# Mixed rows that stay in SBUF across three stages of a hybrid decoder layer, in three of six arms

## What was changed

In the arms a, b and c (`keeps_y`) one tile `y`, 128 partitions x 8 W elements, lives across all three stages. The first stage computes z in its first four tiles, the attention writes the last four, and the last stage reads it as `mix` (by rows: `y_flat`). Its room comes out of `left`, the tile for split weights of the first stage: as many of its last units as `y` takes (`left_low`) lie where `y` does later. z is now W columns wide instead of W rounded up to 64. The stores, the loads and their waits are left out. The other three arms are built as before.

```diff
+        self.w_kept = -(-self.w // P) * P if self.w <= 2 * P else self.w
+        self.keeps_y = tag in ("a", "b", "c")
...
         with ExitStack() as first:
-            left = Pool(nc, first, arm.tag + "g").sb("left", [P, NL - KEPT, 2, KT, P], F32R)
-        q, z, q_sq = (m_.sb(n, [P, GH, QW]) for n in ("q", "z", "q_sq"))
+            borrowed = KT * arm.w_kept // D if arm.keeps_y else 0
+            left = Pool(nc, first, arm.tag + "g").sb("left", [P, 2 * (NL - KEPT) - borrowed, KT, P], F32R)
+        if arm.keeps_y:
+            y_mixed = y_kept[:, 0:KT * W].rearrange("p (k n) -> p k n", n=W)
+        q, q_sq = (m_.sb(n, [P, GH, QW]) for n in ("q", "q_sq"))
+        z, wanted = (y_mixed[:, 0:GH], slice(QW - W, QW)) if arm.keeps_y else (m_.sb("z", [P, GH, QW])[:], slice(0, QW))
...
-            return kept[:, i, part] if i < KEPT else left[:, i - KEPT, part]
+            if i < KEPT:
+                return kept[:, i, part]
+            n = 2 * (NL - 1 - i) + 1 - part
+            if n < borrowed:
+                return left_low[:, n]
+            return left[:, n - borrowed]
...
             sp.wait_ge(out_ok, sum(len(out_lanes(s)) for s in OUT_STEPS))
-            sp.dma_start(y_t[0:GH].rearrange("t p k -> p t k"), z[:, :, QW - W:]).then_inc(y_stored, 16)
+            if not arm.keeps_y:
+                sp.dma_start(y_t[0:GH].rearrange("t p k -> p t k"), z[:, :, QW - W:]).then_inc(y_stored, 16)
...
-            sp.wait_ge(y_stored, 16)
+            if not arm.keeps_y:
+                sp.wait_ge(y_stored, 16)
...
-            for p in range(PAIRS):
-                sp.wait_ge(y_ok, p + 1)
-                sp.dma_start(y_t[GH + p], y[:, p, QW - W:]).then_inc(stored, 16)
-            sp.wait_ge(stored, 16 * PAIRS)
+            if not arm.keeps_y:
+                for p in range(PAIRS):
+                    sp.wait_ge(y_ok, p + 1)
+                    sp.dma_start(y_t[GH + p], y[:, p, QW - W:]).then_inc(stored, 16)
+                sp.wait_ge(stored, 16 * PAIRS)
...
-                nc.vector.scalar_tensor_tensor(out=y[:, p], in0=o[:, p], scalar=norm_pair[:, p:p + 1], in1=rstd[:, p],
+                to, cols_ = (y_kept[:, (GH + p) * W:(GH + p + 1) * W], slice(QW - W, QW)) if arm.keeps_y else (y[:, p], slice(0, QW))
+                nc.vector.scalar_tensor_tensor(out=to, in0=o[:, p, cols_], scalar=norm_pair[:, p:p + 1], in1=rstd[:, p, cols_],
...
+            dve.wait_ge(y_ok, PAIRS)
...
-        mix, h = m_.sb("mix", [P, KT, W]), m_.sb("h", [P, KT, W])
+        mix = y_kept[:, 0:KT * W].rearrange("p (k n) -> p k n", n=W) if arm.keeps_y else m_.sb("mix", [P, KT, W])
+        h = m_.sb("h", [P, KT, W])
...
-            for half, ks in enumerate(HALVES):
-                sp.dma_start(y_raw[:, ks], y_t[ks].rearrange("k p n -> p k n")).then_inc(y_in[half], 16)
+            if not arm.keeps_y:
+                for half, ks in enumerate(HALVES):
+                    sp.dma_start(y_raw[:, ks], y_t[ks].rearrange("k p n -> p k n")).then_inc(y_in[half], 16)
...
-                act.wait_ge(y_in[half], 16)
+                if not arm.keeps_y:
+                    act.wait_ge(y_in[half], 16)
```

More of the change, by code:

```diff
@@ L119, in project_and_delta @@
 def project_and_delta(nc, arm, h0, pre_w, ident_d, w_in, conv_w_d, pick_d, a_log, dt_bias, norm_w_d, eye_d, half_tri_d,
-                      half_later_d, half_cum_d, half_eye_d, half_ones_d, proj, proj_q, u_d, m_d, t_d, tt_d, y_t, raw, u, w_sb):
+                      half_later_d, half_cum_d, half_eye_d, half_ones_d, proj, proj_q, u_d, m_d, t_d, tt_d, y_t, raw, u, w_sb, y_kept, left_low):
     NT, ROWS, W, QW, HEAD, tile_rows = arm.nt, arm.rows, arm.w, arm.made, arm.head, arm.tile_rows
@@ L1070, in evacuate_short @@
                 elif kind == "z":
-                    nc.scalar.activation(z[:, i], src[:, 0:QW], ACT.Silu).then_inc(evac_ok, 1)
+                    nc.scalar.activation(z[:, i], src[:, wanted], ACT.Silu).then_inc(evac_ok, 1)
                     act.wait_ge(evac_ok, NBK * NL + n + 1)
@@ L1309, in _ @@
                         to = q_sum[:, 0:wide(n)] if n < GH else z[:, i] if n <= LAST_Z else out[:, n % OS, 0:QW]
-                        nc.vector.tensor_tensor(to, bank("Q", n)[:, 0:wide(n)], set_b[:, n % 2, 0:wide(n)], ALU.add)\
+                        own = wanted if GH <= n <= LAST_Z else slice(0, wide(n))
+                        nc.vector.tensor_tensor(to, bank("Q", n)[:, own], set_b[:, n % 2, own], ALU.add)\
                           .then_inc(bank_use("Q", n)[0], 1)
@@ L1528, in _ @@
                         rows, win = out_rows(grp, section), out_cols(section)[1]
+                        if arm.keeps_y:
+                            unused = max(0, QW - W - win.start)
+                            rows = slice(rows.start + unused, rows.stop)
+                            win = slice(win.start + unused - (QW - W), win.stop - (QW - W))
                         nc.vector.scalar_tensor_tensor(
@@ L1802, in _, with stick_breaking @@
                     last.then_inc(ot_ps, 1)
-def stick_breaking(nc, arm, u_d, proj_q, w_sb, norm_pair_d, ident_d, head_ones_d, strict_d, y_t, raw, u, w_next):
+def stick_breaking(nc, arm, u_d, proj_q, w_sb, norm_pair_d, ident_d, head_ones_d, strict_d, y_t, raw, u, w_next, y_kept):
     KEY_BLOCKS, NT, W, QW, Q_TILES, HEAD = arm.key_blocks, arm.nt, arm.w, arm.qw, arm.q_tiles, arm.head
@@ L2271, in _, with out_and_ffn @@
                 nc.tensor.matmul(sums[p], head_ones[:], sq[:, p], start=True, stop=True).then_inc(sum_ok, 1)
-def out_and_ffn(nc, arm, y_t, x_t, w_units, post_w, pre_w, ones_d, conv_w_d, conv_b_d, ffn_post_w, out_t, stored, raw):
+def out_and_ffn(nc, arm, y_t, x_t, w_units, post_w, pre_w, ones_d, conv_w_d, conv_b_d, ffn_post_w, out_t, stored, raw, y_kept):
     OWN, W = arm.own, arm.w
@@ L2566, in _ @@
             for half in range(2):
-                pe.wait_ge(y_in[half], 16)
+                if not arm.keeps_y:
+                    pe.wait_ge(y_in[half], 16)
                 keep_busy(nc, b_sum[:, 0:P], zeros[:], 3)
@@ L2612, in _, with out_and_ffn_rows @@
             sums(2, KT - 1, OWN)
-def out_and_ffn_rows(nc, arm, y_t, h0, w_units, w_rows, post_v, pre_v, ident_d, conv_w_d, conv_b_d, ffn_v, out_r, stored, raw):
+def out_and_ffn_rows(nc, arm, y_t, h0, w_units, w_rows, post_v, pre_v, ident_d, conv_w_d, conv_b_d, ffn_v, out_r, stored, raw, y_kept):
     KC = 3
@@ L2635, in out_and_ffn_rows @@
         row_hi, row_lo = m_.sb("row_hi", [P, RG, D], F32R), m_.sb("row_lo", [P, RG, D], F32R)
-        y_flat = m_.sb("y_flat", [P, KT * W])
-        y_raw, hw = y_flat[:].rearrange("p (k n) -> p k n", n=W), y_flat[:].rearrange("p (r d) -> p r d", d=D)
+        y_flat = y_kept[:, 0:KT * W] if arm.keeps_y else m_.sb("y_flat", [P, KT * W])[:]
+        y_raw, hw = y_flat.rearrange("p (k n) -> p k n", n=W), y_flat.rearrange("p (r d) -> p r d", d=D)
         u_hi, u_lo = m_.sb("u_hi", [P, KT, W], F32R), m_.sb("u_lo", [P, KT, W], F32R)
@@ L2707, in load_w @@
                 sp.dma_start(w_raw(n), src).then_inc(w_in[n % RAW], 16)
-            for e, ks in enumerate(HALVES):
-                sp.dma_start(y_raw[:, ks], y_t[ks].rearrange("k p n -> p k n")).then_inc(y_in[e], 16)
+            if not arm.keeps_y:
+                for e, ks in enumerate(HALVES):
+                    sp.dma_start(y_raw[:, ks], y_t[ks].rearrange("k p n -> p k n")).then_inc(y_in[e], 16)
             for n in range(2, KT):
@@ L2800, in _ @@
             for e, ks in enumerate(HALVES):
-                act.wait_ge(y_in[e], 16)
+                if not arm.keeps_y:
+                    act.wait_ge(y_in[e], 16)
                 nc.scalar.copy(y_hi[:, ks], y_raw[:, ks]).then_inc(yh_ok, 1)
@@ L3003, in layer @@
             raw = Pool(nc, across, arm.tag + "x").sb("raw", [P, 2, D])
+            y_kept, left_low = None, None
+            if arm.keeps_y:
+                with ExitStack() as early:
+                    left_low = Pool(nc, early, arm.tag + "x").sb("left_low", [P, KT * arm.w_kept // D, KT, P], F32R)
+                y_kept = Pool(nc, across, arm.tag + "x").sb("y", [P, KT * arm.w_kept])
             with ExitStack() as first_two:
@@ L3006, in layer @@
                 run_stage(nc, project_and_delta, arm, h0, pre_w, ident_d, w_in, conv_w, pick, a_log, dt_bias, gdn_norm_w, eye, half_tri,
-                          half_later, half_cum, half_eye, half_ones, proj, proj_q, u_d, m_blocks, inverse, inverse_t, y_t, raw, u, w_sb)
+                          half_later, half_cum, half_eye, half_ones, proj, proj_q, u_d, m_blocks, inverse, inverse_t, y_t, raw, u, w_sb, y_kept, left_low)
                 w_next = w_rows if arm.by_rows else w_units.rearrange("n p k m -> n p (k m)")
-                run_stage(nc, stick_breaking, arm, u_d, proj_q, w_sb, sb_norm_pair, ident_d, head_ones, strict, y_t, raw, u, w_next)
+                run_stage(nc, stick_breaking, arm, u_d, proj_q, w_sb, sb_norm_pair, ident_d, head_ones, strict, y_t, raw, u, w_next, y_kept)
             if arm.by_rows:
```

(4 more changed lines are left out.)

## The computation

```python
def reference(x, ...):
    ...
        u = rmsnorm(h, attn_pre_norm[l])
        q_g, k_g, v_g, a_g, b_g, z_g, q_s, k_s, v_s = jnp.split(u @ w_in[l], split_idx, axis=-1)
        y_g = gated_deltanet(q_g, k_g, v_g, a_g, b_g, z_g, ...)
        y_s = stick_breaking(q_s, k_s, v_s, sb_norm_w[l])
        mix = jnp.concatenate([y_g, y_s], axis=-1) @ w_out[l]
        h = h + rmsnorm(mix, attn_post_norm[l])
        f = conv_glu_ffn(rmsnorm(h, ffn_pre_norm[l]), w_ffn_up[l], ffn_conv_w[l], ffn_conv_b[l], w_ffn_down[l])
        h = h + rmsnorm(f, ffn_post_norm[l])
```

## Baseline

| | us |
|---|---|
| median of 3 runs (lowest, highest) | 932.89 (929.62, 954.56) |
| the profiled execution, its own time | 929.96 |
| its span on the slowest core (core 2, 242 rows) | 927.5 |
| TensorE busy in that span | 835.9 (90%) |
| VectorE / ScalarE / GpSimd busy | 564.1 / 489.1 / 311.2 |
| HBM read / written by this core | 86.39 MB / 20.74 MB |

### Profiler output for the unedited kernel

The page is one execution under the profiler, slowest core; times in us unless marked ns, Lnnn a source line. Parts: engine busy times, 40 slices in busy tenths (PEclk is TensorE's granted clock), DMA queues, the critical chain, the costliest instruction groups (busy, mean ns, idle before and its releaser), DMA issues. The chain is left out here.

```text
span 927.5 us, 17768 instructions; the slowest of 8 cores (872.4 to 927.5 us)
## 1 busy us (share of the span) xinstructions
PE 835.9 (90%) x6734; PEld 742.2 (80%) x6734; DVE 564.1 (61%) x990; ACT 489.1 (53%) x942; POOL 311.2 (34%) x436
## 2 busy tenths in 40 slices
PE   3999999899898889858999999999769999999993
PEld 3888889888897778637878877878459999999993
DVE  4655589769956953423554354545644799998432
ACT  5778655775579446423332232323366766666431
POOL 2536434425466532210343133232300345444001
PEclk9899999999999999969999999999879999999997
DMA  7667794653435534105124040000066267665631
GB/s 253 171 148 153 146 187 108 137 162 89 139 77 149 124 80 91 43 22 168 53 85 138 1 132 14 1 1 1 1 229 205 69 183 202 187 203 170 207 102 45
DMA packets 100922, 108.34 MB, mean 117 GB/s; under 512 B 31051, under 2 KB 84811, under 8 KB 100833
## 3 DMA queue, kind: packets, MB, share of 16 engines
q1 hardware_dynamic: 100833, 107.16, 42.6%
HBM read 86.39 MB, written 20.74 MB: 116 GB/s over the span
## 5 line engine op out<-in xcount | busy, mean ns | idle before, releaser
L1553 PE MATMUL bg_ring<-bx_u,bg_kept 128*128 128x388 f32 (+6 forms) x728 | 121.7, 321 | 3.3 <-DVE bg_out L1285 3.3
L2550 PE MATMUL bf_b_acc<-bf_u_hi,bf_w_hi 128*128 128x244 f32 x416 | 116.6, 280 | 0.0
L2550 PE MATMUL bf_b_acc<-bf_u_hi,bf_w_lo 128*128 128x244 f32 x416 | 114.7, 276 | 0.0
L2550 PE MATMUL bf_b_acc<-bf_u_lo,bf_w_hi 128*128 128x244 f32 x416 | 114.3, 275 | 0.0
L1553 PEld LDWEIGHTS bg_ring<-bx_u,bg_kept 128*128 128x128 f32 (+1 forms) x728 | 104.9, 188 | 11.6 <-DVE bg_out L1285 4.2
L2013 POOL TENSOR_TENSOR bs_a_row<-bs_a_row,bs_c_row 128x768 f32<-128x768 f32 (+2 forms) x40 | 56.7, 1417 | 135.0 <-DVE bs_c_row L2110 135.0
L1553 PE MATMUL bg_ring<-bx_u,bg_left 128*128 128x388 f32 (+2 forms) x600 | 99.6, 323 | 2.2 <-DVE bg_out L1285 2.1
L1553 PEld LDWEIGHTS bg_ring<-bx_u,bg_left 128*128 128x128 f32 x600 | 94.4, 190 | 4.0 <-DVE bg_out L1285 2.8
L1285 DVE SCALAR_TENSOR_TENSOR bg_out<-bg_ring,bg_conv_w,bg_out 128x384 f32<-128x384 f32 (+2 forms) x120 | 68.1, 567 | 32.6 <-ACT bg_out L1055 29.5
L2550 PEld LDWEIGHTS bf_b_acc<-bf_u_lo,bf_w_hi 128*128 128x128 f32 x416 | 78.9, 190 | 0.1
L2550 PEld LDWEIGHTS bf_b_acc<-bf_u_hi,bf_w_hi 128*128 128x128 f32 x416 | 78.5, 189 | 0.1
(11 more groups left out here) (271 smaller groups left out, 1990.5 us busy)
## 6 DMA issues: line engine op xcount, KB each, us to landing
bx_raw<-w_units SPq DMA_DIRECT2D x34, 512.0 KB, 4.5
bf_w_more<-w_units SPq DMA_DIRECT2D x34, 512.0 KB, 4.4
bu_d<-bx_u SPq DMA_DIRECT2D x16, 512.0 KB, 7.4
bg_region<-bproj SPq DMA_DIRECT2D x26, 256.0 KB, 4.6
bx_raw<-w_in SPq DMA_DIRECT2D x12, 512.0 KB, 3.9
bx_u<-bu_d SPq DMA_DIRECT2D x4, 1536.0 KB, 8.8
bx_raw<-h SPq DMA_DIRECT2D x10, 512.0 KB, 4.8
bproj<-bg_out SPq DMA_DIRECT2D x24, 192.0 KB, 3.4
```

What stands on the lines that cost most here:

```text
L1553: last = nc.tensor.matmul(to, weights(tile, wt)[:, k, 0:m], u[:, p, b % 2, k, cols], start=(j == 0), stop=(j == len(parts) - 1))
L2550: last = nc.tensor.matmul(result(r)[:, 0:n], w[:, s, k], right(k, v), start=(first and i == 0), stop=(final and i == len(parts) - 1))
```

## Timing with the edit

Change in run time: -0.76%.

The changed kernel took 927.72 us (median of 20 runs, 922.15 to 957.07), the kernel before 935.76 us (20 runs, 929.62 to 977.05). The ratio is 0.9924, with a 95% interval of 0.9906 to 0.9942: 0.76% faster, 7.1 us of 935.76, inside 2%.

A forecast was written before the change was run, and what follows sets the result against it. The 242-row arm's core, TensorE busy 90% of its span, bounds the kernel. Savings of 3.8 + 2.4 + 1.8 = 8.0 us, taken as 8 to 9 us off 932.9 us, gave 924.0 us, range 917 to 931.

The forecast's parts named there:

- Only the slowest core counts, and the others are floors: Whole program: ends with the 242-row arm's core, 927.5 us; 126-row cores (919.0 us at most) and 302-row core (912.6) are floors.
- The store of z, 3.8 us: First stage border: the store of z, landing after 3.8 us, goes with its wait, saving about 3.8 us.
- The attention's last store, 2.4 us: Second stage border: the last of four stores, landing about 2.4 us after issue, goes, saving 2.4 us.
- An earlier first output matmul, 1.8 us: Start of last stage: with rows in place, the first output matmul starts about 1.8 us earlier.
- An earlier weight stream, "some tenths" at most: Last stage: weight stream starts two issues earlier and shares queues with 1 MB less, hiding at most some tenths more.
- The sum, 8.0 us: Span of the 242-row arm's core: 3.8 + 2.4 + 1.8 = 8.0 us less, to about 919.5 us.
- The time, 924.0 us: Whole kernel: median 932.9 us less 8 to 9 us, some lost again when another core is last; 1% less.
- The clock as the way to slower: Slowest core: shorter pauses cost its clock lead (0.968 to 0.945), adding 22 us, about 944 us; slower by over 2%: 0.04.

## Looking back

### Why the prediction was right, and the step that failed

The main cause of the measured outcome (ratio 0.9924, interval 0.9906 to 0.9942) is that the slowest core, the one of the 242-row arm, no longer waits at its two borders of stages for stores of rows that the next stages read on the same core. On one chip its span fell from 930.6 to 924.1 us (medians). With the store at the first border put back alone it was 927.8 us, with the stores and loads of the second put back alone 927.6 us. At one clock (an estimate by a straight line of span against granted clock) the whole change takes 6.5 us off, and the two halves cost 4.1 and 3.0 us when they come back. With all of them put back, and only the new place in SBUF kept, the gain was gone: 1.0037 of the kernel before (1.0011 to 1.0063).

**Only the slowest core counts, and the others are floors.** Right. With the change in the 242-row arm alone the time was 0.9939 of the kernel before (0.9907 to 0.9971). The untouched 302-row core stayed at 913 us (912.9 and 913.4 on one chip), but its runs reach 920 to 928 us, and in 4 of 29 executions of the whole change it was the last, as the prediction had allowed for. That may be a part of why the core's 6.5 us became 6 us of time.

**The store of z, 3.8 us.** Right: the first stage no longer waits for it. In the traces the pause between VectorE's last z and the attention's first instruction went from 5.79 to 1.82 us (3.97). Put back alone it cost the core 3.7 us.

**The attention's last store, 2.4 us.** Right, in the same way. That pause went from 3.58 to 1.14 us (2.44). The Trainium skill, page "SBUF — State Buffer", section "The DMA setup-cost knee", says that every transfer pays about 2 us however small it is. Worked out from that page's fit, an estimate, a store of 122 KB would take 2.3 us and one of 488 KB 3.1 us. The trace agrees for the first, with 2.4 us; the second took 3.8 us, and there the measurement decides.

**An earlier first output matmul, 1.8 us.** This step failed. It had the first output matmul start as soon as two weight tiles and the first half of the rows are split. ScalarE and VectorE did have the first half of the rows split earlier, at about 685.9 us in place of 687.7, but TensorE was busy with zero matmuls that the kernel issues to keep its clock up: 46 passes, 7.0 us of them, run in order ahead of the first output matmul. In the trace before, the load hid behind them: the first half was split at 687.7 us and the matmul began at 688.25 us. The first output matmul came 7.23 us after the stage's start before and 7.05 us after. Without 18 of the 46 passes it came after 6.22 us, right behind the last that was left. The other traces with all 46 have 7.2 to 8.1 us, so the 0.2 us between before and after lie inside that spread. The prediction took TensorE's start from its operands and left out its own queue.

**An earlier weight stream, "some tenths" at most.** Too small. Without the load ahead of it the fifth weight tile was there earlier: ScalarE rounds it 8.5 us after the stage's start in place of 10.3. ScalarE's queue has that rounding ahead of the first result's square, and TensorE no longer waits 0.85 us for the square. From the first output matmul to the end of the sums of squares the stage is 1.2 us shorter. On the chip where all was compared, putting the load back cost 1.1 us there too (27.23 against 26.13 us). So the last stage gave about 1.2 us, at most 1.4, where 1.8 were forecast, and by another way: that the size came near is luck.

**The sum, 8.0 us.** The four stretches give 7.8 us in the pair of traces. The medians of the span give 6.5 us on the chip where all was compared, the two halves put back one by one 7.2 us.

**The time, 924.0 us.** Measured 927.72 us, inside the range of 917 to 931. The drop was about right (8.9 us forecast; 8.0 us by the medians, 7.1 us by the ratio). The base was not: it was the median of three runs, 932.89 us, and over 20 runs the kernel before takes 935.76 us. That is 2.9 of the 3.7 us by which the forecast was off.

**The clock as the way to slower.** The fear was that shorter pauses cost this core its higher clock. It didn't come: the core's granted clock was 0.966 before and 0.967 after, as medians on one chip. The price set on it, 22 us for a clock that is lower by 0.023, was also high (on the 90% in which TensorE is busy it would be 20): over the executions here 0.01 of clock goes with 5.4 to 6.7 us, which makes 12 to 15 us, an estimate. But the clock is why the two profiled executions differ by 1.5 us only. The clock fell to half at about 401 us in the one and at about 395 us in the other, within the same instructions, and again earlier at the end of the attention. The two stages that hold those stretches took 6.6 us more in the trace after.

### What to carry to other kernels

A store that ends a stage costs its whole landing time there, 2.4 to 3.8 us here, when the stage waits for it and the consumer sits on the same core. For what an earlier operand is worth at a stage's start, read the engine's own queue first: matmuls that were put there to pass the time of a load stay when the load goes, and have to be counted again. And before a gain of 1% is read from a pair of profiles, lay the stretches side by side, and look at the granted clock of those that the change doesn't touch.

### What the runs showed of the hardware

The same instructions on the same core meet the fall of the clock at different points. Over 20 executions of the changed kernel the span of core 2 went from 919.9 us at a mean clock of 0.971 to 931.4 us at 0.959. In the trace after, TensorE had no pause of more than 0.9 us in the 20 us ahead of the fall, and was busy 3.72 of 5 us in the window from 390 to 395 us. In the trace before it was busy 3.72 of 5 us in the same window, and the clock held for 6 us more. The Trainium skill, page "TensorE: Matmul & The Clock Gate", section "What's actually happening", says that the clock follows how busy the engine has been of late, and has only two levels; the windows at 1.00 and 0.50 agree with the two levels. Two matmuls of 128 columns took 0.44 us at the one and 0.69 us at the other.

The zero matmuls that bring the clock back took 7.0 to 8.0 us for the same 46 passes in six traces of kernels that keep the rows. So this start of a stage varies by 1 us with no change of its code. It goes with the moment at which the clock rises: about 3.7 us after the stage's start in the trace after, and about 6.2 us after it in the trace with 28 passes.
